# x turned by DMA transposes instead of TensorE transposes in a two-layer recurrent decoder

## The edit

TensorE's transposes, the use of a bank for them (`XT`) and ScalarE's copy are taken out. SP issues, for each chunk, eight DMA transposes of 128x128 from `xa` to `xT` instead: the first five chunks ahead of its loop, behind its wait for the GQK slab, and then chunk n + 5 at the top of its step n. Before a chunk's transposes SP waits for the chunk two before it to be turned, for the last reader of the `xT` buffer, and for the load of `xa`. The readers of `xT` on TensorE, and GpSimd's loads into `xa`, now wait for the transposes' semaphores.

```diff
--- before.py
+++ after.py
@@ -26,7 +26,7 @@
 
 SEMS = (
     "consts_ready", "params_in", "w8_in", "w2_in", "w8_ready", "nA_exp", "nA_ready", "dtb_ready", "gb_ready", "gain_ready",
-    "ln_in", "xa_in0", "xa_in1", "xa_in2", "xa_in3", "xr_in0", "xr_in1", "stored0", "stored1",
+    "ln_in", "xa_in0", "xa_in1", "xa_in2", "xa_in3", "xT_in0", "xT_in1", "xr_in0", "xr_in1", "stored0", "stored1",
     "a0_filled", "a0_read", "a1_filled", "a1_read",
     "halo_set", "halo_kept", "dgw_ready",
     "sq_ready", "e8_ready", "sp_ready", "lnk_ready", "g_ready", "neglbr_ready", "cc_ready", "E_ready",
@@ -75,7 +75,6 @@
     use("CV3", a1 and even)
     use("OP1", out)
     use("GR", a1 and even)
-    use("XT", it <= NU - 5)
     use("GT", a1 and even)
     return names
 
@@ -242,6 +241,10 @@
         def a_sem(name, it, what):
             return S["a%d_%s" % (A_USE[name, it] % 2, what)]
 
+        def x_turned(x):
+
+            return S["xT_in%d" % (x % 2)], 16 * KC * (x // 2 + 1)
+
         def w_slab(l, s):
             return w[:, (NSLAB * l + s) % NSLOT]
 
@@ -259,7 +262,23 @@
             params(gain[:], gain_d)
             params(convw[:], conv_d)
             e.wait_ge(*w_loaded(0, GQK_))
+            def x_transposes(x):
+
+                if x >= NU:
+                    return
+                if x >= 2:
+                    e.wait_ge(*x_turned(x - 2))
+                if x >= 6:
+                    e.wait_ge(*a_filled("ZG", x - 6))
+                e.wait_ge(S["xa_in%d" % (x % 4)], 16 * (x // 4 + 1))
+                for kc in range(KC):
+                    e.dma_start(out=xT[:, (x // 2) % 3, kc, chunk_sl(x)], in_=xa[:, x % 4, kc * 128:(kc + 1) * 128],
+                                transpose=True).then_inc(S["xT_in%d" % (x % 2)], 16)
+
+            for x in range(5):
+                x_transposes(x)
             for n in range(NU + 2):
+                x_transposes(n + 5)
                 if n < NU:
                     c = n % NCH
                     src = x_d if layer(n) == 0 else x1_d
@@ -294,7 +313,7 @@
                 src = x_d if layer(n) == 0 else x1_d
                 c = n % NCH
                 if n >= 4:
-                    e.wait_ge(*a_filled("XT", n - 8))
+                    e.wait_ge(*x_turned(n - 4))
                 if layer(n):
                     e.wait_ge(S["stored%d" % (c % 2)], 16 * (c // 2 + 1))
                 e.dma_start(out=xa[:, n % 4, :], in_=src[c * 128:(c + 1) * 128, :]).then_inc(S["xa_in%d" % (n % 4)], 16)
@@ -529,7 +548,8 @@
                 if it % 2 == 0:
                     s, c0 = (K_, Q_)[k // 2], (k % 2) * 256
                     if k == 0:
-                        e.wait_ge(*a_read("XT", 2 * b - 3))
+                        e.wait_ge(*x_turned(2 * b))
+                        e.wait_ge(*x_turned(2 * b + 1))
                 else:
                     s, c0 = (V_, GQK_)[k // 2], (k % 2) * 256
                 if h0 == 0:
@@ -672,7 +692,7 @@
                     b = m // 2
                     if it == -1:
                         e.wait_ge(S["w8_ready"], 1)
-                    e.wait_ge(*a_read("XT", m - 4))
+                    e.wait_ge(*x_turned(m))
                     a_free("SM", it)
                     bank = a_bank("SM", it)
                     for kc in range(KC):
@@ -834,14 +854,6 @@
                     for h in range(4):
                         ins = mm(I[0][0:64, 256 + h * 64:256 + (h + 1) * 64], T1s[:, h, :], Ms[:, h, :])
                     ins.then_inc(S["x12_filled"], 1)
-                if it <= NU - 5:
-                    x4 = it + 4
-                    e.wait_ge(S["xa_in%d" % (x4 % 4)], 16 * (x4 // 4 + 1))
-                    a_free("XT", it)
-                    bank = a_bank("XT", it)[:].bitcast(BF16)
-                    for kc in range(KC):
-                        ins = e.transpose(bank[:, kc * 128:(kc + 1) * 128], xa[:, x4 % 4, kc * 128:(kc + 1) * 128], ident_bf[:])
-                    ins.then_inc(a_sem("XT", it, "filled"), 1)
                 if a1 and even:
                     b = it // 2 + 1
                     if it == -2:
@@ -1011,10 +1023,6 @@
                 if has_p:
                     e.wait_ge(S["x12_filled"], n + 1)
                     act(TT[0:64, n % 2, :, 64:128], h4(I[0][0:64, 256:512]), AF.Copy, scale=-1.0).then_inc(S["tt_ready"], 1)
-                if it <= NU - 5:
-                    x4 = it + 4
-                    src = a_bank("XT", it)[:].bitcast(BF16).rearrange("p (k c) -> p k c", k=KC)
-                    evac("XT", it, xT[:, (x4 // 2) % 3, :, chunk_sl(x4)], src, AF.Copy)
                 if has_p:
                     e.wait_ge(S["w_filled"], n + 1)
                     act(wT[:, n % 2], h4(RO[:, :]), AF.Copy, scale=-1.0).then_inc(S["wT_ready"], 1)
```

## The computation

```
proj = x @ w_in                       # per layer; split into DN q,k,v,z,b,a and GLA q,k,v,z,r
q,k,v = silu(causal_conv4(DN q,k,v)); q,k = l2norm(q)/sqrt(128), l2norm(k)
beta = sigmoid(b); g = -exp(a_log) * softplus(a + dt_bias)
o_dn  = gated_delta_rule_chunked(q, k, v, g, beta)      # 4 heads, dk = dv = 128, chunks of 64
o_dn  = head_rms_norm(o_dn, dn_norm_g) * silu(z)
log_f = log_sigmoid(r @ gate_w2 + gate_b) / 16
o_gla = gla_chunked(gq / 8, gk, gv, log_f)              # 4 heads, dk = 64, dv = 128
o_gla = head_rms_norm(o_gla, gla_norm_g) * silu(gz)
y = concat(o_dn, o_gla) @ w_out
x = layer_norm(2**0.5 * x + y, ln_g, ln_b)              # two layers, one after the other
```

## Where the time went without the edit

| | before |
|---|---|
| time, median of 3 runs | 1255.39 us (1251.92 to 1293.09) |
| profiled execution: its own time | 1259.05 us |
| profiled execution: span of the slowest core | 1257.5 us |
| TensorE busy | 1106.8 us (88%) |
| VectorE busy | 673.3 us (54%) |
| ScalarE busy | 669.0 us (53%) |
| GpSimd busy | 559.6 us (45%) |
| chain of waits | PE 65%, ACT 13%, issue 10%, DVE 8%, DMA 2%, POOL 2% |

### Its profile

One profiled execution on the slowest core, in us unless ns is written; L12 is line 12 of the kernel. 1 busy time (PEld: TensorE's weight loads), 2 busy tenths in 40 slices (PEclk: granted clock), 3 DMA queues, 4 the chain that ended last, 5 costly groups with the idle time before them and its releaser, 6 DMA issues.

```text
span 1257.5 us, 50392 instructions; the slowest of 8 cores (1248.8 to 1257.5 us)
## 1 busy us (share of the span) xinstructions
PE 1106.8 (88%) x19824; PEld 810.8 (64%) x19824; DVE 673.3 (54%) x1546; ACT 669.0 (53%) x1909; POOL 559.6 (45%) x875
## 2 busy tenths in 40 slices
PE   3578998989899998999998898999989899998773
PEld 3457766767676776666666676676767677676541
DVE  0134555565565646664554564655565565556554
ACT  1336556555555565555564556555555655655442
POOL 9433444445444453454454453453545344444222
PEclk9789999999999999999999999999999999999886
DMA  9995011111011111166164211111111011111110
GB/s 121 159 165 76 11 44 45 44 37 45 11 45 44 45 45 36 45 92 97 44 98 83 51 55 28 45 44 44 37 44 32 15 36 36 36 36 36 36 36 34
DMA packets 38292, 66.32 MB, mean 53 GB/s; under 512 B 6800, under 2 KB 25264, under 8 KB 38064
## 3 DMA queue, kind: packets, MB, share of 16 engines
q0 software_dynamic: 27552, 27.38, 17.0%
q1 hardware_dynamic: 10512, 35.72, 8.3%
HBM read 73.69 MB, written 16.78 MB: 72 GB/s over the span
## 4 chain that ended last, share of the span: by engine, by line
PE 65%; ACT 13%; issue 10%; DVE 8%; DMA 2%; POOL 2%; ACTq 0%; DVEq 0%; POOLq 0%
PE A L518 43%; PE I L518 13%; DMA w<-w_in 2%; ACT L866 2%; PE P L518 2%; DVE V L1025 2%; PE RO L518 2%; ACT og L866 2%; ACT ET L866 1%; ACT gA L866 1%; PE A L843 1%; PE RA L518 1%; PE TB L802 1%; DVE gB L1135 1%; DVE S L1028 1%
## 5 line engine op out<-in xcount | busy, mean ns | idle before, releaser
L518 PE MATMUL A<-xT,w 128*128 128x256 bf16 (+1 forms) x2176 | 277.2, 276 | 28.0 <-DMA w<-w_in 15.4
L518 PEld LDWEIGHTS A<-xT,w 128*128 128x128 bf16 (+1 forms) x2176 | 200.1, 98 | 66.3 <-issue 38.5
L518 PE MATMUL A<-w,xT 128*128 128x512 bf16 (+1 forms) x1024 | 196.4, 330 | 8.0 <-issue 3.3
L288 POOL TENSOR_TENSOR dgw<-ident,convw 128x1024 fp32r<-128x1024 f32 x96 | 182.0, 1896 | 0.0
L518 PEld LDWEIGHTS A<-w,xT 128*128 128x128 bf16 x1024 | 80.5, 98 | 82.8 <-issue 13.0
L518 PE MATMUL A<-raw,dgw 128*128 128x256 f32 x768 | 116.5, 295 | 12.5 <-issue 6.7
L518 PE MATMUL A<-w,oT 128*128 128x512 bf16 x512 | 123.6, 385 | 3.6 <-ACT oT L866 2.6
L518 PE MATMUL I<-V 32*32 32x32 f32 (+1 forms) x7168 | 102.6, 203 | 27.2 <-DVE V L1025 19.8
L518 PEld LDWEIGHTS I<-V 32*32 32x32 f32 x7168 | 87.6, 109 | 47.3 <-issue 39.2
L518 PEld LDWEIGHTS A<-raw,dgw 128*128 128x128 f32 x768 | 99.2, 192 | 19.3 <-issue 17.7
L1028 DVE SCALAR_TENSOR_TENSOR xr<-xr,A 128x512 f32<-128x512 f32 x64 | 44.0, 687 | 104.3 <-PE A L518 104.3
(11 more groups left out here) (179 smaller groups left out, 2353.3 us busy)
## 6 DMA issues: line engine op xcount, KB each, us to landing
xr<-x SPq DMA_DIRECT2D x32, 512.0 KB, 3.8
w<-w_in POOLq DMA_DIRECT2D x14, 1024.0 KB, 25.1
xa<-x POOLq DMA_DIRECT2D x32, 256.0 KB, 3.9
x<-xr SPq DMA_DIRECT2D x16, 512.0 KB, 2.9
y<-xr SPq DMA_DIRECT2D x16, 512.0 KB, 2.6
w<-w_out POOLq DMA_DIRECT2D x4, 1024.0 KB, 37.3
lng<-ln_g SPq DMA_DIRECT2D x2, 512.0 KB, 7.8
lnb<-ln_b SPq DMA_DIRECT2D x2, 512.0 KB, 9.7
```

The costliest lines, as they stand in the source:

```text
L288: return e.tensor_tensor(out=out, in0=in0, in1=in1, op=op)
L518: return e.matmul(out, lhsT=lhsT, rhs=rhs, start=start, stop=stop)
```

## Measured

Run time went up by 2.7%.

The changed kernel takes 1288.93 us (median, 1285.76 to 1311.28) beside 1254.70 us for the kernel before: a ratio of 1.027, 95% interval 1.0248 to 1.0291, so 34 us slower. The profiled execution has a span of 1286.3 us on its slowest core.

A forecast was written before the change was run, and what follows sets the result against it. The prediction took TensorE to bound the steady part (busy 88%, 65% of the chain of waits). It summed 1255.4 - 18 (steady gain) + 27 (start cost) = 1264 us, range 1246 to 1292.

The forecast's parts named there:

- slower by over 2%: Whole kernel: a measured time more than 2% above the kernel before; chance 0.26, beside 0.69 within 2% and 0.05 faster.
- The term of the start: Start: first projections wait for two turned chunks, next step near 78 us; cost about 28 us, 27 in the sum.
- the price of turning two chunks: Start, on SP: sixteen issues at about 0.4 us and a landing near 3.9 us, together about 10 us.
- The term of the steady part: About 28 steps behind the start: transposes and copy leave the chain, about 0.65 us a step, roughly 18 us gained.
- a small part of ScalarE's copy: Steady steps: the copy to xT mostly overlaps the copy of TT; with the transposes it counts about 0.65 us a step.
- no new wait: Steady part: SP has most of a 36 us step for eight transposes, so no new wait was expected.
- GpSimd's later slabs: Start: GpSimd holds its later weight slabs until chunk 0 is turned, but they should land before their use.

## Review

### Why the loss was larger than forecast

**The main cause.** The kernel lost 34 us because nothing can be projected until chunks 0 and 1 are turned, and SP starts to turn them only behind its wait for the fourth slab of weights (GQK), with slow issues behind that. TensorE's first projection moved from 19.6 to 74.1 us, and the marker of step 0, ScalarE's copy to wT, from 101.75 to 141.25 us (median of the cores). With the wait alone moved behind the first five chunks' transposes, the kernel took 1257.85 us, 0.26% over before (interval 0.04 to 0.48%): 31 of the 34 us were gone. Even so it is not faster than before.

**The direction, and the shape of the sum.** The prediction was 1264 us: a loss at the start and a smaller gain in the steady part. Both terms are there, with these signs; both sizes were off, and both errors went the same way. The loss of 2.7% lies on the side, slower by over 2%, to which it gave a chance of 0.26.

**The term of the start was sized too small: 27 us forecast, 39.5 us measured.** The step that failed is the price of turning two chunks. The prediction took sixteen issues at 0.4 us, from the issue of a plain DMA, and a landing of 3.9 us, about 10 us. A DMA transpose held SP for 1.1 to 1.6 us, and 7.9 us passed from the start of the last issue until it had landed: 27.7 us from SP's first issue at 46.38 us to the first projection at 74.10 us, 17.7 more than forecast. The other pieces were near: the wait ended at 46.4 us (50.5 forecast), the block of K and Q took 13.9 us (15.2), and 5.1 us passed behind it (2.5), so that the next step began at 93.15 us where 78 was forecast.

With one plain copy per chunk instead, which leaves out the turning, and with the wait kept, the first projection started at 50.74 us and the kernel took 1271.26 us. Step 0's copy to wT came at 123.25 us there, so the transposes cost 18.0 us of the start beyond such copies; the other 21.5 us are the wait and what follows from it, with the copies' own 4.4 us. The two parts do not add up as independent costs: the block of K and Q that they delay had been hidden behind weight loads, so moving the wait alone gave 32.5 us of the start back.

GQK itself came earlier than before (46.4 instead of 50.5 us). In the changed kernel GpSimd did not issue the two slabs behind it until chunk 0 was turned; that these no longer competed with it is likely. With the plain copies, where they were also issued behind it, GQK landed at 46.2 us; with the moved wait, where they were issued at 28 us, at 49.7 us. No run varied this alone.

**Landing under load.** Between 46 and 58 us, with no slab under way, a transpose landed in 2.3 us (median); between 58 and 74 us, with two slabs loading, in 8.0 us. The Trainium skill's page "DMA: Bandwidth & Descriptors", section "Issuing engines are not separate DMA queues", states that transfers started by different engines run on the same 16 DMA engines and interleave. The trace agrees: here SP's transposes took 3.5 times as long once GpSimd's slabs were on their way.

**The term of the steady part was sized too large: 18 us forecast, 5 to 9 us measured.** Between the profiled executions the steps behind step 0 gave back 9.25 us, but that of the kernel before was a long one (the median of its cores' spans was 1251.9 us; over 22 other runs this averaged 1247.5); by these averages some 5 us are left (an estimate). The prediction added TensorE's transposes (0.55 us in the chain of waits) and a small part of ScalarE's copy, 0.65 us a step. The 19 quiet steps, away from the start and from the change of layer, became shorter by only 0.24 us each. The step that failed is that work which the chain passes through was taken for work whose removal shortens the chain. TensorE's next matmuls, w into RO, need the tile TT, which ScalarE copies at the same time; without the transposes TensorE waits 0.83 us for that copy and starts w 1.50 us behind the matmuls before it, as it did with them (1.51 us). With eight transposes put back at the old place, the kernel with the moved wait took 1261.59 us (ratio to before 1.0034, beside 1.0026 without them; the median of its cores' spans 1.0 us longer on average), and its quiet steps were not longer; 13 to 15 us would have had to come back.

The gain came from ScalarE: its 1.02 us copy to xT held the copy to wT by 0.27 us in each step, where the prediction counted about 0.1. A copy of that size put back into 27 steps of the kernel with the moved wait made the median of the cores' spans 4.1 us longer on average over the runs, and the 19 quiet steps 2.1 us longer in sum. It held wT by 0.16 us only, as it did not have to wait for the transposes.

**What held.** In the steady part SP's eight transposes a step made no new wait: with one plain copy in their place the quiet steps had the same length to within 0.6 us in ten steps. GpSimd's later slabs were held back at the start, as forecast, and TensorE did not wait for them in the first steps (no such wait from 74 to 150 us).

**What stays open.** About half of the 9.25 us stands in the seven steps around the change of layer, where the second layer's weights are loaded. In that stretch the cores of one execution differ by 5 us (259.1 to 263.9 us before), and no run was made for it. It may be no gain at all but the length of the one profiled execution of the kernel before.

### What to carry to other kernels

When work moves from a compute engine to a DMA queue, look first at where the issuing engine stands in its program when the first result is wanted: a wait that was harmless there, for a residual load needed much later, can hold up the whole start. Ahead of removing work on the chain of waits, ask what the next instruction would then wait for; if that arrives at the same moment, the removal gives nothing. Price a kind of DMA that the trace doesn't hold as unknown, with a wide range, and not as the plain DMA beside it. A gain of a few us read from one profiled execution of each kernel should be held against how much the runs of one kernel differ.

### What the runs showed of the hardware

In the changed kernel a DMA transpose of 128x128 bf16 from SBUF to SBUF held SP's queue for 1.09 us at least and 1.20 us in the median over 256 of them. The plain copy of a whole chunk, eight times the bytes, held it for 0.59 us at least and 0.61 us in the median over 32 (count, ns min/median/max):

```profile
L275 SPq DMA_TRANSPOSE xT<-xa x256: 1087/1202/2798, 46.4 to 1082.8; - x128
```

```profile
L274 SPq DMA_DIRECT2D xT<-xa x32: 593/606/1432, 46.3 to 1054.4; - x32
```

A transpose landed in 2.3 us at best, and in 8.0 us (median) beside two slabs of weights. The eight transposes of a chunk thus take SP about 10 us, which fits easily into a 36 us step and badly into a start.
